# Sigmoid gates taken from PSUM by ScalarE, gate by gate, in a two-block transformer kernel

**Profile.** The page is one execution under the profiler, slowest core; times in us unless marked ns, Lnnn a source line. Parts: engine busy times, 40 slices in busy tenths (PEclk is TensorE's granted clock), DMA queues, the critical chain, the costliest instruction groups (busy, mean ns, idle before and its releaser), DMA issues.

```text
span 2476.2 us, 35527 instructions
## 1 busy us (share of the span) xinstructions
PE 2295.9 (93%) x15008; PEld 2056.6 (83%) x15008; DVE 1660.0 (67%) x2231; ACT 1306.4 (53%) x1610; POOL 306.1 (12%) x243
## 2 busy tenths in 40 slices
PE   6889989889999999999998789898999789899999
PEld 6689989578888888878887679788999779788999
DVE  5655544548889898888887465846674364846774
ACT  4554434447777777776776443444443543344442
POOL 0200000220000000000002243340000443340000
PEclk9999998979999999999999789899999989899999
DMA  7325444029999999999998112234445312244544
GB/s 240 103 103 188 162 163 144 27 93 362 349 338 350 348 352 337 361 341 329 359 351 297 52 52 69 79 126 136 164 161 170 119 52 69 70 135 137 185 162 148
DMA packets 162373, 481.77 MB, mean 195 GB/s; under 512 B 8992, under 2 KB 102304, under 8 KB 130976
## 3 DMA queue, kind: packets, MB, share of 16 engines
q1 hardware_dynamic: 162208, 479.43, 55.5%
HBM read 478.35 MB, written 1.05 MB: 194 GB/s over the span
## 4 chain that ended last, share of the span: by engine, by line
PE 84%; DVE 9%; ACT 4%; issue 1%; SPq 1%; POOL 1%; DMA 0%; DVEq 0%; ACTq 0%
PE pb L480 82%; PE pb L488 2%; DVE TM L1851 1%; DVE rX L1845 1%; DVE W L1845 1%; ACT wH L1267 1%; DVE W L1836 1%; ACT rX L1264 1%; DVE rX L1836 1%; DVE sm L1979 0%; DVE sm L2618 0%; DVE TM L1836 0%; DVE mX L1836 0%; DVE W L2621 0%; ACT mX L1264 0%
## 5 line engine op out<-in xcount | busy, mean ns | idle before, releaser
L1836 DVE TENSOR_TENSOR ringL<-ring,wH 128x2048 fp32r<-128x2048 f32 (+2 forms) x420 | 928.5, 2212 | 366.8 <-ACT wH L1267 366.5
L1267 ACT ACTIVATE wH<-ring 128x2048 fp32r<-128x2048 f32 (+2 forms) x467 | 866.2, 1857 | 462.9 <-PE pb L480 438.0
L480 PE MATMUL pb<-nH,wH 128*128 128x272 f32 (+2 forms) x2056 | 614.7, 299 | 34.6 <-DVE nL L1836 34.6
L480 PE MATMUL pb<-nL,wH 128*128 128x272 f32 (+2 forms) x2056 | 595.7, 290 | 0.0
L480 PE MATMUL pb<-nH,ringL 128*128 128x272 f32 (+2 forms) x2056 | 595.4, 290 | 0.0
L480 PEld LDWEIGHTS pb<-nH,wH 128*128 128x128 f32 x2056 | 400.6, 195 | 45.8 <-issue 43.7
L2739 POOL TENSOR_TENSOR ringL<-ring,wH 128x512 fp32r<-128x512 f32 (+1 forms) x161 | 234.0, 1481 | 1403.9 <-ACT wH L1267 1403.9
L480 PEld LDWEIGHTS pb<-nL,wH 128*128 128x128 f32 x2056 | 400.2, 195 | 2.0
L480 PEld LDWEIGHTS pb<-nH,ringL 128*128 128x128 f32 x2056 | 400.3, 195 | 0.0
L480 PE MATMUL pb<-wH,xgH 128*128 128x512 f32 x704 | 284.0, 403 | 0.0
L480 PE MATMUL pb<-wH,xgL 128*128 128x512 f32 x704 | 279.8, 398 | 0.0
(11 more groups left out here) (276 smaller groups left out, 3295.3 us busy)
## 6 DMA issues: line engine op xcount, KB each, us to landing
ring<-w_exp_in SPq DMA_DIRECT2D x176, 1024.0 KB, 5.0
ring<-w_exp_out SPq DMA_DIRECT2D x88, 1024.0 KB, 5.0
ring<-w_up SPq DMA_DIRECT2D x44, 1024.0 KB, 4.9
ring<-w_in SPq DMA_DIRECT2D x28, 1024.0 KB, 5.1
ring<-w_ffn_in SPq DMA_DIRECT2D x22, 1024.0 KB, 4.9
ring<-w_down SPq DMA_DIRECT2D x32, 704.0 KB, 4.2
ring<-w_out SPq DMA_DIRECT2D x16, 1024.0 KB, 5.2
ring<-w_gate SPq DMA_DIRECT2D x16, 1024.0 KB, 5.5
```

The source lines that it names most:

```text
L480: return pe.e.matmul(out, lhsT, rhs, start=start, stop=stop, **kw)
L1267: return act.e.activation(out, x, ACT.Copy, **kw)
L1836: return dve.e.tensor_tensor(out, x, y, op)
```

**Timings so far.**

| | before |
|---|---|
| median of three runs | 2483.18 us (2478.49 to 2486.36) |
| profiled execution | 2478.01 us, span 2476.2 us |
| PE busy | 2295.9 us (93%) |
| DVE busy | 1660.0 us (67%) |
| ACT busy | 1306.4 us (53%) |
| POOL busy | 306.1 us (12%) |

**Computes.**

```python
def hybrid_mixer(n, ...):
    proj = n @ w_in
    ...
    o_a = gated_deltanet(aq, ak, av, az, aa, ab, conv_a, a_log, dt_bias, a_out_norm)
    o_b = dsa_attention(bq, bk, bv, iq, ik, iw, q_norm, k_norm, kidx_norm, ...)
    gates = jax.nn.sigmoid(n @ w_gate + b_gate).reshape(Bsz, T, 2, D)
    y = gates[:, :, 0] * (o_a @ w_branch_a) + gates[:, :, 1] * (o_b @ w_branch_b)
    return y @ w_out
```

**Change tried.** In the weave, ScalarE now runs each gate's sigmoid as soon as the gate's matmuls are done: it reads the PSUM bank, adds the bias as the activation's own operand, and writes the SBUF gate. VectorE's bias pass and the two sigmoids over halves are gone. The PSUM bank is released by ScalarE instead of VectorE, and VectorE's later product waits for the one gate that it reads instead of its half.

```diff
@@ -903,7 +903,7 @@
                     yield
                     yield from until(("o", 2))
                     for c in range(8):
-                        yield from pair(c, "gate", pj.dve, from_token[L])
+                        yield from pair(c, "gate", pj.act, from_token[L])
 
                 def col_stats(steps, name, n, end):
 
@@ -1581,6 +1581,11 @@
                             copy(dst[:, key, :], PB.of((what, L, key))[:, 0:T2]).then_inc(*pj.act.up((what, L, key)))
                         return evacuate
 
+                    def gated(key):
+                        act.wait_ge(*pj.pe.at(("gate", L, key)))
+                        f(gate[:, key, from_token[L]:T2], PB.of(("gate", L, key))[:, 0:T2 - from_token[L]], ACT.Sigmoid,
+                          bias=C("b_gate", 16 * L + key, 1)).then_inc(*pj.act.up(("gate", L, key)))
+
                     for c, part in ((2, 0), (3, "k"), (0, 0), (1, "q"), (4, 0), (5, "v")):
                         yield from pair(c, conv)
                         if part:
@@ -1601,11 +1606,7 @@
                     yield
                     yield from until(("o", 2))
                     for c in range(8):
-                        yield from pair(c, lambda key: None)
-                    for z in range(2):
-                        act.wait_ge(*pj.dve.at(("gate", L, 8 * z + 7)))
-                        g_ = gate[:, 8 * z:8 * z + 8, from_token[L]:T2]
-                        f(g_, g_, ACT.Sigmoid).then_inc(*pj.act.up(("gate", L, z)))
+                        yield from pair(c, gated)
 
                 def col_stats(steps, name, n, src, scale, ready):
                     for i in range(n):
@@ -2361,12 +2362,6 @@
                                 dve.wait_ge(*pj.dve.last())
                         ins.then_inc(*pj.dve.up(("conv", L, key)))
 
-                    def biased(key):
-                        dve.wait_ge(*pj.pe.at(("gate", L, key)))
-                        t0 = from_token[L]
-                        ts(gate[:, key, t0:T2], PB.of(("gate", L, key))[:, 0:T2 - t0], C("b_gate", 16 * L + key, 1),
-                           ALU.add).then_inc(*pj.dve.up(("gate", L, key)))
-
                     for c, part in ((2, 0), (3, "k"), (0, 0), (1, "q"), (4, 0), (5, "v")):
                         yield from pair(c, conv)
                         if part:
@@ -2385,7 +2380,7 @@
                     done.add("z")
                     yield from until(("o", 2))
                     for c in range(8):
-                        yield from pair(c, biased)
+                        yield from pair(c, lambda key: None)
 
                 def col_stats(steps, name, n, scaled):
                     yield
@@ -2679,7 +2674,7 @@
                     for g in (2 * pr, 2 * pr + 1):
                         for z in (1, 0):
                             s_ = gate[:, 8 * z + g, from_token[L]:T2]
-                            dve.wait_ge(*pj.act.at(("gate", L, z)))
+                            dve.wait_ge(*pj.act.at(("gate", L, 8 * z + g)))
                             dve.wait_ge(*tail.pe.at(("branch", L, g, z)))
                             tt(s_, s_, PB.of(("branch", L, g, z))[:, 0:T2 - from_token[L]], ALU.mult).then_inc(
                                 *tail.dve.up(("gated", L, g, z)))
```

**Outcome.** Change in run time: +0.44%.

The median went from 2482.49 to 2493.14 us, each over six runs (2478.15 to 2486.36 before, 2486.82 to 2495.41 after). The ratio is 1.0044, with a 95% interval of 1.003 to 1.0057: slower by about 10.6 us. The predicted range of 2476 to 2497 us holds it, but only in its slower part: the likeliest case, 2486 us and no change that can be told, was too favourable, and the class that came, slower by over 0.3%, had been given a chance of 0.22.

A forecast was written before the change was run, and what follows sets the result against it. The prediction took TensorE's matmuls to set the pace in the attention part of both hybrid layers. It summed 7.0 us lost less 3.8 won to about 3 us slower: 2486 us, between 2476 and 2497.

The forecast's parts named there:

- the likeliest case: Whole kernel: about 3 us slower at 2486 us, within 0.3% of before, chance 0.70.
- VectorE's bias passes and the half sigmoids leave the end of the gates: After each layer's last gate matmuls: one gate's pass replaces bias and half sigmoid, about 1.9 us less, 3.8 in both.
- about 11 further loads: ScalarE, softmax woven with gates: six sigmoids between exponentials add about 11 table loads, 14 us of ScalarE per layer.
- most of the loads hide in the exponential's wait: ScalarE in the softmax: most of 14 us per layer hides, as the exponential waited 1.87 us for VectorE anyway.
- two turns in which load and sigmoid meet the weight copy: Softmax turns with the 1.90 us weight copy: load and sigmoid, 1.8 us, show as about 0.8 us at each.
- the seam: Where the softmax stops and TensorE already waited for ScalarE's copies: load and sigmoid cost about 1.9 us per layer.
- The sum: Both hybrid layers: 7.0 us lost less 3.8 won, about 3 us slower, 0.1%.
- The named way to the slower side: ScalarE's softmax turns: half of 28 us of loads exposed on top, about 2500 us; slower by over 0.3% had 0.22.

**Why the prediction was wrong in size.**

- **The main cause.** The time was lost to switching ScalarE's table between the softmax's exponential and the gates' sigmoid, above all in those turns (one softmax unit each) that also carry a weight copy. The change adds ten loads of 1.28 us per layer. With the sigmoid exchanged for the exponential, so that only the loads go, the kernel took 2477.81 us instead of 2493.14; with only the loads added to the kernel before, it took 2493.17 us; with all the loads kept but the 1.90 us weight copy moved one turn away from them, 2481.28 us, against 2482.18 us for the kernel before. So leaving out the gates' loads, 22 with the one per layer that was there before, 28.2 us of ScalarE, gave back 15.3 us; moving the copy away from them gave back 11.9 us; and the change without its loads is about 4 us faster than the kernel before.
- **That VectorE's bias passes and the half sigmoids leave the end of the gates, for 1.9 us per layer: right.** TensorE resumes 2.05 and 1.97 us sooner after the last gate matmul.
- **That about 11 further loads come per layer: right but for one.** Six switches to the sigmoid and five back make 11, and one of them was there before: ten, 20 in both layers.
- **That most of the loads hide in the exponential's wait of 1.87 us for VectorE: this step failed.** Two things were wrong with it. First, the wait isn't there in every turn: where the weight copy stands it is 0.51 us, since the copy already fills it. Second, it was taken for a wait whose end nothing on ScalarE moves, but a late exponential makes the next one late. The chain of the kernel after shows the loop:

```profile
1614.59 0.62 ACT W L1264 x2
...
1615.24 0.18 DVE sm L1852
...
1615.44 1.41 DVE W L1840
...
1617.05 0.36 DVE W L1846
...
1617.42 0.45 DVE sm L2642
...
1617.90 0.03 ACT W L1264
```

 VectorE runs in order: the reciprocal and the scaling of one unit wait for its exponential, and the next unit's score and maximum (the line of 0.36 us and the one of 0.45 us ahead of 1617.90) stand behind them. So the chain leaves TensorE altogether and goes round ScalarE and VectorE, 5.94 us for the turn with switches and weight copy and 3.31 us for the one behind it. The prediction put 0.8 us on each of two turns in which load and sigmoid meet the weight copy, and 1.9 us on the seam, the end of the softmax, where TensorE waits for ScalarE's last copies. In the first layer the two turns, each with the one behind it, cost 2.57 and 1.57 us more than before, and the seam 1.53 us; the turns between added 0.1, and the softmax stretch as a whole (first exponential to the matmuls behind the seam) 5.78 us where 3.5 was forecast. Of the 2.57 us about 1.05 stand in the scaling at 1615.44 us, which took 1.41 instead of 0.36 us while GpSimd was splitting the chunk just copied. The same pass took 1.34 us in the run with the exponential for the sigmoid, whose stretch was 34.83 us; it costs time only where the chain goes through VectorE.
- **A term that was not in the sum at all: TensorE's clock behind the seam.** Before, the gates that follow the softmax ran at a granted clock of 1.00, 29.19 us. After, TensorE first stood for 3.03 us, and a little later its matmuls ran at the lower of its two levels, 1.2 instead of 2.4 GHz, for about 3.4 us (start, us, TensorE's timeline; a matmul of this shape takes 0.43 us there and 0.29 us else):

```profile
1640.52 0.61 PE L480 MATMUL pb<-W,TM 16*128 16x16 f32 x4 [3.03 <-ACT W L1267]
...
1642.47 0.43 PE L480 MATMUL pb<-nL,wH 128*128 128x272 f32 x1
...
1645.41 0.43 PE L480 MATMUL pb<-nH,ringL 128*128 128x272 f32 x1
...
1645.96 0.29 PE L480 MATMUL pb<-nH,ringL 128*128 128x272 f32 x1
```

  Over these gates the clock is 0.94, and the same 232 matmuls took 30.73 us, 1.5 us more. In the first layer of the two runs without the loss (exponential for sigmoid, and copy a turn later), with stops of 1.05 and 1.23 us, the clock stayed at 1.00 and the gates took 29.4 us. In the second layer it isn't as clean: they took 27.94 us before (stop of 0.76 us) and 30.25 us after (3.02 us), but 29.5 us at a clock of 0.94 in those two runs as well, with stops of 1.12 and 1.22 us. So of its 2.3 us only 0.8 went away with the loads or with the moved copy, and that the loads cost the rest isn't shown.
- **The sum.** Per layer 3.5 lost and 1.9 won was forecast, about 3 us in both. The profile shows 5.8 and 6.4 us lost in the softmax, 1.5 and 2.3 to the clock, and 2.05 and 1.97 won. The named way to the slower side, that every second turn of ScalarE becomes nearly as long as TensorE's and the loads are exposed, is nearest to what happened, but in the turns with a weight copy ScalarE's became longer (5.94 us, against 3.34 us for TensorE), and it cost 7 us above the likeliest time, where it had put 14.
- The Trainium skill, page "ScalarE: Activation LUTs", section "What ACT_TABLE_LOAD costs", gives a switch 1283 ns for the load and about 1380 ns for a drain, 2.66 us in all. The trace agrees with the load, 1.28 us each, and shows no drain beside it: from the end of the accumulator read at 1609.27 us to the start of the sigmoid at 1610.58 us it is 1.31 us. An estimate by the page's sum, 20 x 2.66 = 53 us of ScalarE, would be twice what the profile has.

**What to carry to other kernels.**

Before an activation is moved into a stretch of another one's, count the table switches that the merged order makes, and price each from a load in the profile. Then look at the worst turn, not the mean: a wait on the same engine hides a switch only if nothing else, such as a weight copy, already fills it, and only if the late result doesn't feed the next turn. Where it does, moving the other long item one turn away can give back most of what the switches cost: here 11.9 us, where taking the switches out gave back 15.3.

**What was not expected of the hardware.**

Where TensorE stopped for 2.3 to 3.0 us at the end of the softmax, 1.5 to 3.3 us were lost over the next 232 matmuls at the lower clock; with stops of 0.7 to 0.8 us none was, and with stops of 1.05 to 1.23 us it was once so and once otherwise in either of two runs. What decides it there stays open. And a VectorE scaling of 128x272 that took 0.36 us elsewhere took 1.41 us at 1615.44 us while GpSimd was splitting a weight chunk, which lengthened the turn behind the worst one by about a microsecond:

```profile
1612.94 5.03 POOL L2734 TENSOR_TENSOR ringL<-ring,wH 128x512 fp32r<-128x512 f32 x4 [15.95 <-ACT wH L1267]
```

The Trainium skill, page "SBUF — State Buffer", section "SBUF: two separate sides", says that VectorE and GpSimd share a port pair, and that a GpSimd instruction and a VectorE one that runs in a two-port mode, or that has two SBUF inputs while GpSimd reads SBUF, keep each other out of it for the whole instruction. The two passes overlap in this trace as that would have it, but which mode the scaling ran in wasn't read, and no run here separated the two. An overlap doesn't always cost: with the weight copy moved, a scaling of this shape at 1617.92 us took 0.36 us inside a split that ran from 1616.84 to 1621.89 us.
